# Decoder block with routed experts: the router taken one token tile at a time, its affine folded into the router weights, three weight places of the second expert instead of one, and the w_ada sums at other points

## The diff under test

- The w_ada quarters are sent and summed at other points: four more of them before the recurrent part and the attention, four fewer behind it. The last two w_out steps are ordered so that token tile 0 is complete before tile 1, and the last step of tile 1 comes behind tile 0's router product.
- The first norm, the residual sum, the second norm, the transposes, the router product and the top-k run for each tile by itself. x is loaded again, one tile at a time, into a stage, and ScalarE permutes it into the order of the rows; the residual sum is made in that order, so the permuted normalised copy is no longer made.
- The affine is multiplied into the router weights ahead; the second norm's factor is applied to the logits and to the one-hot of the gather.
- Expert 1 has three places of its own (`ysum`, the residual's buffer, the transposed tokens) instead of one. The fourth part of the first gather stands inside expert 0. After the second expert pair VectorE copies x back in its old order.

```diff
-        late_sum = [wide[:, :], slot4[:, 1024:2048]] + 3 * [wide[:, :], RT[:, TKC:TKC + 4, :].rearrange("p h t -> p (h t)")]
+        late_sum = [wide[:, :], slot4[:, 1024:2048], wide[:, :], RT[:, THF:THF + 4, :].rearrange("p h t -> p (h t)")] \
+            + 2 * [wide[:, :], RT[:, TKC:TKC + 4, :].rearrange("p h t -> p (h t)")]
...
+        x_stage = RT[:, THF:THF + NH, :].rearrange("p h t -> p (h t)")
+        y_square, x2_square = RN[:, 1024:1024 + BLK], RN[:, 3072:3072 + D]
+        router_s = RN[:, 1536:2112].rearrange("p (k c) -> p k c", k=KT)
+        router_a = RN[:, 2112:2752].rearrange("p (k c) -> p k c", k=KT)
+        bias_sum, bias40, bias_diag = RN[:, 2752:2788], RN[:, 2800:2840], RN[0:36, 2848:2884]
+        x2T = RT[:, 0:KT, :]
+        h2T = x2T
 
...
+        sel_rstd = part[:, 2 * NE:4 * NE].rearrange("p (t e) -> p t e", t=TT)
+        rstd2 = st[:, 40:42]
+        blocks_of = lambda w: w.rearrange("p (k c) -> p k c", c=BLK)
+        AHEAD = [blocks_of(RT[:, KT:2 * KT, :].rearrange("p a b -> p (a b)")), blocks_of(RH[:, :]),
+                 blocks_of(RT[:, 0:KT, :].rearrange("p a b -> p (a b)"))]
...
             block_half("S4", 1)
+            late(10)
+            block_half("HIa", 0)
+            late(11)
+            late(12)
+            block_half("HIa", 1)
             send("w1v", w1(a["cmp_w1_v"]))
-            block_half("HIa", 0)
-            late(9)
             wait(sp, "products", 8)
             send("w1k", w1(a["cmp_w1_k"]))
-            block_half("HIa", 1)
-            late(10)
+            late(13)
             block_half("HIb", 0)
+            late(14)
...
+            out_half(2, 0)
+            late(28)
+            late(29)
+            late(30)
+            late(31)
+            out_half(3, 0)
             out_half(2, 1)
-            late(25)
-            late(26)
...
-            for s in (2, 3, 1, 0, 4, 5):
+            for s in (1, 0, 2, 4, 3, 5):
                 wait(sp, f"freed{s}", len(SLOT_LOADS[s]))
                 sp.dma_start(dst_of(s), expert_halves(0)[s]).then_inc(sig(f"expert_landed{s}").sem, 16)
             used(sp, ("out", 3, 1))
-            sp.dma_start(ysum.rearrange("p t d -> p (t d)"), expert_halves(1)[0]).then_inc(sig("ahead_landed").sem, 16)
-
-            def expert_rest(e):
-
-                for s, src in enumerate(expert_halves(e)):
-                    if s:
-                        wait(sp, "expert_used", (e - 1) * HB + (s + 1))
-                        sp.dma_start(dst_of(s), src).then_inc(sig(f"expert_landed{s}").sem, 16)
-
-            wait(sp, "expert_used", 1)
-            sp.dma_start(dst_of(0), expert_halves(2)[0]).then_inc(sig("expert_landed0").sem, 16)
-            expert_rest(1)
-            expert_rest(2)
+            wait(sp, "rows_sent", 16 * 8)
+            wait(sp, "x_permuted1")
+            ahead = [w.rearrange("p k c -> p (k c)") for w in AHEAD]
+            sp.dma_start(ahead[0], expert_halves(1)[0]).then_inc(sig("ahead_landed0").sem, 16)
+            wait(sp, "x2_ready", 8)
+            sp.dma_start(ahead[1], expert_halves(1)[1]).then_inc(sig("ahead_landed1").sem, 16)
+            wait(sp, "logits1")
+            sp.dma_start(ahead[2], expert_halves(1)[2]).then_inc(sig("ahead_landed2").sem, 16)
+
+            def next_piece(e, s, used_of):
+
+                wait(sp, "expert_used", used_of * HB + (s + 1))
+                sp.dma_start(dst_of(s), expert_halves(e)[s]).then_inc(sig(f"expert_landed{s}").sem, 16)
+
+            for s in range(HB):
+                next_piece(2 if s < 3 else 1, s, 0)
+            for s in range(3, HB):
+                next_piece(2, s, 1)
             with sp.Fori(3, NE) as e:
-                wait(sp, "expert_used", (e - 1) * HB + 1)
-                sp.dma_start(dst_of(0), expert_halves(e)[0]).then_inc(sig("expert_landed0").sem, 16)
-                expert_rest(e)
+                for s in range(HB):
+                    next_piece(e, s, e - 1)
 
 
             wait(sp, "flag_ready")
...
+            X2_BANKS = [5, 6, 0, 5, 6, 0, 1, 5]
+
+            def x2_transposed(tt):
+
+                for c in range(4):
+                    wait(pe, "x2_ready", 4 * tt + c + 1)
+                    if tt == 0 and c == 1:
+                        wait(pe, "bias_copied")
+                    if tt == 0 and c == 3:
+                        wait(pe, "x2T_act", 1)
+                    if tt == 1 and c < 2:
+                        wait(pe, "x2T_act", 4)
+                    if tt == 1 and c == 2:
+                        wait(pe, "y_copied", 7)
+                    for j in range(4):
+                        k = 4 * c + j
+                        last = tr(bank[X2_BANKS[4 * tt + c]][:, j * P:(j + 1) * P], x_t[:, tt, k * P:(k + 1) * P], ident)
+                    last.then_inc(sig("x2_T").sem, 1)
+
+            def logits(tt):
+
+                if tt == 0:
+                    wait(pe, "y_copied", 6)
+                else:
+                    wait(pe, "logits_read", 1)
+                for c in range(4):
+                    if tt == 0 or c < 2:
+                        wait(pe, "x2T_act", 4 * tt + c + 1)
+                    else:
+                        wait(pe, "x2T_dve", c - 1)
+                    for k in range(4 * c, 4 * c + 4):
+                        last = mm(bank[2][:, 64 * tt:64 * tt + 40], x2T[:, k, tt * P:(tt + 1) * P], router_a[:, k, :],
+                                  start=k == 0, stop=k == KT - 1)
+                inc(last, f"logits{tt}")
 
             wait(pe, "exps", 2 * NH)
             wait(pe, "probsT_copied1", NH)
             out_steps(0, 0)
             wait(pe, "probsT_copied0", NH)
             wait(pe, "gate_taken", 4)
-            late_row(4, bank[7][:, 0:S])
...
+            wait(pe, "rows_taken", 7)
+            late_row(7, bank[7][:, 0:S])
+            out_steps(3, 0, (0,))
+            wait(pe, "rows_taken", 8)
+            out_steps(3, 0, (1,))
+            out_steps(2, 1, (0,))
+            out_steps(3, 1, (0,))
+            out_steps(2, 1, (1,))
+            wait(pe, "y_copied", 4)
+            wait(pe, "router_folded")
+            mm(bank[6][:, 0:36], ones[:, :], bias_sum, start=True, stop=False)
+            inc(mm(bank[6][:, 0:36], ones[0:36, :], bias_diag, start=False, stop=True), "router_bias")
+            x2_transposed(0)
+            logits(0)
+            out_steps(3, 1, (1,))
+            x2_transposed(1)
+            logits(1)
             wait(pe, "y_copied", 2)
-            late_row(6, bank[3][:, 0:S])
-            out_steps(3, 1)
...
+            def gather_part(n, m):
+
+                if m >= 3:
+                    pe.wait_ge(sig("gathered_used").sem, (n - 1) * 4 + 1)
+                elif not isinstance(n, int):
+                    pe.wait_ge(sig("gathered_used").sem, (n - 1) * 4)
+                for k in range(4 * m, 4 * m + 4):
+                    for tt in range(TT):
+                        last = mm(bank[GB[m % 3]][:, (k % 4) * P:(k % 4 + 1) * P], x_t[:, tt, k * P:(k + 1) * P],
+                                  onehot[:, tt, :], start=tt == 0, stop=tt == TT - 1)
...
+            for m in range(3):
+                gather_part(1, m)
+            wait(pe, "y_copied", 8)
...
+                        if k == 4 and first:
+                            gather_part(1, 3)
...
+                wait(act, f"x_again{tt}", 16)
+                do(fn(by_rows(x_t[:, tt, :]), in_rows(x_stage), ACT.Copy), sig(f"x_permuted{tt}"))
+            do(fn(st[:, 43:44], ones[:, 0:1], ACT.Sqrt))
...
+            y_squares(0, 0)
+            y_squares(0, 1)
+            send_row(6, bank[7][:, 0:S])
+            y_squares(1, 0)
+            y_squares(1, 1)
+            send_row(7, bank[7][:, 0:S])
+            y_squares(2, 0)
+            y_squares(3, 0)
+            second_norm(0)
+            x2_squares(0)
+            y_squares(2, 1)
             wait(act, "rows_sent", 16 * 8)
-            for m in range(0, 8, 2):
-                wait(act, "x2_T", m + 1)
-                for k in (2 * m, 2 * m + 1):
-                    do(fn(h2T[:, k, :], bank[1 + m % 4][:, (k % 2) * S:(k % 2 + 1) * S], ACT.Identity, bias=aff[:, 3, k:k + 1],
-                          scale=aff[:, 2, k:k + 1]), sig("x2_copied0") if k % 2 else None)
+            x2T_copies(0, range(4))
+            y_squares(3, 1)
+            second_norm(1)
+            x2T_copies(1, range(2))
...
+            wait(pool, "rec_squares")
+            pool.dma_start(x_stage, a["x"][0:P, :]).then_inc(sig("x_again0").sem, 16)
...
+            wait(pool, "x_permuted0")
+            pool.dma_start(x_stage, a["x"][P:2 * P, :]).then_inc(sig("x_again1").sem, 16)
...
+                q = slice(32 * n, 32 * n + 32)
+                do(tt_op(by_rows(y[:, tt, :])[:, :, q].rearrange("p b q -> p q b"),
+                         bank[OUT_BANKS[n][tt]][:, :].rearrange("p (q b) -> p q b", b=KB),
+                         RG[:, 0, n * BLK:(n + 1) * BLK].rearrange("p (q b) -> p q b", b=KB), ALU.mult), sig("y_copied"))
...
```

(127 more changed lines are left out.)

326 lines of the change are left out of this document (136 added, 190 removed).

## The computation

```python
x = x + gt1 * rmsnorm(y, g_post_mix)              # y = mixed @ w_out
h = rmsnorm(x, g_pre_ffn) * (1.0 + sc2) + sh2     # the "affine" of the second half
lg = h @ w_group + b_group                        # 4 groups
le = h @ w_router + b_router                      # 32 experts in 4 groups of 8
# best group of lg; the best 2 experts of that group in le; softmax weights of both
for e in range(32):
    hid = silu(h @ w_gate[e]) * (h @ w_up[e])     # w_gate, w_up: 2048 x 512
    y2 += (hid * weight[:, e]) @ w_down[e]        # w_down: 512 x 2048
x = x + gt2 * rmsnorm(y2, g_post_ffn)
```

## The kernel as it stood

| | before |
|---|---|
| time, median of 3 runs | 1618.26 us (1617.37 to 1618.91) |
| time of the profiled execution | 1616.58 us |
| span of the profiled execution | 1614.5 us |
| TensorE busy | 1508.3 us (93%) |
| VectorE busy | 667.6 us (41%) |
| ScalarE busy | 227.9 us (14%) |
| DMA traffic | 589.90 MB, mean 365 GB/s |
| expert gate/up products (L953) | 446.9 us busy, 2032 matmuls |
| expert down products (L980) | 228.5 us busy, 1024 matmuls |

### Its profile

How to read it: one execution, slowest core, us unless ns; L and a number is a source line. 1 busy time by engine, 2 the same in 40 slices (tenths; PEclk the granted TensorE clock), 3 DMA queues, 4 the chain that set the end, 5 groups by cost and what they waited for, 6 DMA issues and landing times.

```text
span 1614.5 us, 19259 instructions
## 1 busy us (share of the span) xinstructions
PE 1508.3 (93%) x7824; PEld 850.7 (53%) x7824; DVE 667.6 (41%) x1188; ACT 227.9 (14%) x439; POOL 33.7 (2%) x55
## 2 busy tenths in 40 slices
PE   4898999999999996699999999999999999999996
PEld 2787888865555443454554455455455444444542
DVE  1664556754777674422322323223232232232323
ACT  2000311111232004010110100110111011011012
POOL 2000000000001000000000000000000000000001
PEclk9898999999999998899999999999999999999999
DMA  9999186776888998299999999999999999999993
GB/s 360 380 361 386 62 310 249 277 271 251 313 313 306 378 367 356 108 424 415 429 428 429 429 428 429 428 429 428 429 429 429 429 429 429 428 429 429 429 427 161
DMA packets 97789, 589.90 MB, mean 365 GB/s; under 512 B 5440, under 2 KB 7968, under 8 KB 72400
## 3 DMA queue, kind: packets, MB, share of 16 engines
q1 hardware_dynamic: 95376, 580.93, 88.5%
q0 software_dynamic: 1696, 5.66, 1.0%
q10 hardware_dynamic: 672, 2.66, 0.4%
HBM read 587.07 MB, written 2.16 MB: 365 GB/s over the span
## 4 chain that ended last, share of the span: by engine, by line
PE 82%; DMA 10%; DVE 3%; SPq 2%; issue 1%; ACT 1%; ACTq 0%; DVEq 0%
PE bank L953 25%; PE bank L980 12%; PE bank L913 7%; PE bank L845 7%; DMA ring<-in_w_up 7%; PE bank L601 5%; PE bank L930 5%; PE bank L635 3%; PE bank L564 3%; PE bank L803 3%; DMA ring<-in_w_ada 2%; SPq L349 2%; PE bank L614 2%; PE bank L617 2%; DMA RX<-in_x 1%
## 5 line engine op out<-in xcount | busy, mean ns | idle before, releaser
L953 PE MATMUL bank<-ring,RN 128*64 128x512 f32 x2032 | 446.9, 592 | 2.9 <-DMA ring<-in_w_up 1.5
L953 PEld LDWEIGHTS bank<-ring,RN 128*64 128x64 f32 x2032 | 173.9, 137 | 264.3 <-issue 262.8
L980 PE MATMUL bank<-ring,RN 128*64 128x512 f32 x1024 | 228.5, 598 | 16.6 <-issue 16.6
L1873 DVE TENSOR_TENSOR RN<-bank,RN 64x512 f32<-64x512 f32 x32 | 22.2, 693 | 388.6 <-ACT RN L1256 388.6
L980 PEld LDWEIGHTS bank<-ring,RN 128*64 128x64 f32 x1024 | 85.0, 137 | 138.0 <-issue 138.0
L1880 DVE COPY RG<-bank 64x512 f32<-64x512 f32 x64 | 44.1, 689 | 233.9 <-PE bank L980 233.5
L913 PEld LDWEIGHTS bank<-RN,RH 128*128 128x128 f32 x1024 | 117.2, 194 | 13.7 <-issue 12.2
L913 PE MATMUL bank<-RN,RH 128*128 128x128 f32 x1024 | 120.3, 279 | 1.4 <-DVE RN L1816 1.4
L930 PE MATMUL bank<-RG,RN 128*128 128x512 f32 x256 | 114.1, 599 | 1.6 <-DVE RG L1880 1.6
L564 PE MATMUL bank<-RH,ring 128*128 128x256 f32 x448 | 106.8, 404 | 7.4 <-ACT RH L1061 7.4
L845 PE MATMUL bank<-ring,RT 128*128 128x512 f32 x256 | 111.1, 594 | 0.8 <-DVE RT L1704 0.8
(11 more groups left out here) (339 smaller groups left out, 1090.7 us busy)
## 6 DMA issues: line engine op xcount, KB each, us to landing
ring<-in_w_up SPq DMA_DIRECT2D x64, 2048.0 KB, 18.3
ring<-in_w_down SPq DMA_DIRECT2D x64, 2048.0 KB, 14.3
ring<-in_w_gate SPq DMA_DIRECT2D x63, 2048.0 KB, 14.2
ring<-in_w_ada SPq DMA_DIRECT2D x32, 2048.0 KB, 12.9
ring<-in_w_in SPq DMA_DIRECT2D x19, 2048.0 KB, 9.1
ring<-in_w_ada SPq DMA_DIRECT2D x32, 1024.0 KB, 14.9
ring<-in_w_out SPq DMA_DIRECT2D x8, 2048.0 KB, 12.1
ring<-in_w_in SPq DMA_DIRECT2D x8, 1792.0 KB, 13.1
```

Source lines behind the costliest of these rows:

```text
L953: last = mm(bank[0][64 * s:64 * s + 64, :], tokT[:, k, q * CAP:(q + 1) * CAP], w[:, k % 8, :], start=k == 0, stop=k == KT - 1, skip_group_ ...
L980: last = mm(bank[2 + n % 2][64 * (n // 2):64 * (n // 2) + 64, :], hidT[:, k * CAP:(k + 1) * CAP], wdn[:, n * BLK:(n + 1) * BLK], start=k = ...
```

## Expected

The serial path from the last w_out product to the first expert was taken to bound the kernel. The gather starting 17.1 us earlier plus 1.5 us more gave 18.6 us; 1600 us was predicted, range 1591 to 1611 us.

## On the chip

About level: a run takes 0.43% less time than it did.

The changed kernel takes 1611.01 us (median of five runs, 1610.59 to 1613.04) against 1618.26 us (five runs too, 1617.37 to 1620.11): a ratio of 0.9957, 95% interval 0.9942 to 0.9972, or 7.25 us faster. 18.3 us were forecast. The profiled execution was the slowest of the five (1613.04 us); its span is 1610.9 us, 3.6 us under the span before.

A forecast was written before the change was run, and what follows sets the result against it.

The forecast's parts named there:

- the forecast 18.6: Routing stage: gather starts 17.1 us earlier, plus 1.5 us from the gather quarter inside expert 0 and its dropped token wait.
- The expert loop gives back neither time nor waits and shifts with its start: Expert loop: TensorE busy 196.36 of 200 us, DMA full at 428 GB/s; an earlier start carries through; chance of faster 0.91.
- The two extra places bring nothing after the start: Expert 1's pieces: slots still wait for release, DMA stays near-equal limit at 4.9 us a piece; places only supply earlier start.
- Most of the router product's 3.67 us goes under the remaining w_out products: Routing: tile 0's share moves under about 14 us of remaining products, taking most of 3.67 us off the path.
- the moment of 634.3 us: Routing: the second logits were to end then, after the last product at 627.5 us.
- Four w_ada quarters move, at no cost, to where VectorE and DMA have room: Four w_ada quarters of 5.25 us each move to where VectorE and DMA have room; no cost entered in the total.
- The way to slower that was named: Sums delay scan and attention, or x's second load delays squares and last sums: 21 us exposed, about 1621 us; slower 0.05.
- About 5.5 us of stall before tile 0's router product: Routing: an added stall of about 5.5 us, because ScalarE makes the squares ahead of its copies.

## Review

### Why the prediction was right and wrong

Main cause. The kernel became faster because the routing behind the last w_out product is shorter: 19.4 us instead of 36.1 us to the first gather. The permuted copy, the residual sum and squares of tile 0, the copies with the affine, the biased and transposed logits and half of the top-k have left that path. It became only 7.25 us faster (3.05 us in a later group of runs), where 18.3 us were forecast, because three things were not in the sum. The new places of the w_ada sums cost 4.7 to 6.5 us ahead of w_out. The router product of tile 0 went ahead of the last w_out step in full, 3.5 us. And TensorE's clock fell to half behind its stalls; keeping it up with unread products gave back 7.2 us.

The moments, in us:

| | before | forecast | changed | changed, with fillers |
|---|---|---|---|---|
| input projection's first block starts | 187.1 | | 184.2 | 184.6 |
| w_out starts | 506.8 | 506.8 | 510.4 | 510.7 |
| last w_out product ends | 621.8 | 627.5 | 635.1 | 635.3 |
| router product of the last tile ends | 647.0 | 634.3 | 648.3 | 645.0 |
| one-hot ready, gather starts | 657.9 | 640.8 | 654.5 | 650.5 |
| gate/up of expert 0 end | 682.5 | 663.9 | 679.5 | 672.6 |
| down of expert 0 end | 694.0 | | 689.3 | 682.4 |
| end of the span | 1614.5 | | 1610.9 | 1605.0 |

(663.9 is 682.5 less the forecast 18.6; the column with fillers comes from the later group of runs. The forecast names no start of w_out; 506.8 is where it stands if moving the sums costs nothing.)

In this profile the gather starts 13.7 us after its forecast moment. 3.6 us of this is the start of w_out. About 4 us lie within w_out: tile 0's router product, 3.5 us, and a last step that took 8.65 us at a granted clock that was 0.66 at its start (6.96 us in another profile of the same kernel), less a stall that was 0.9 us shorter than forecast. 6.5 us lie between the last w_out product and the end of tile 1's router product, 13.3 us where the forecast had 6.8 us; 3.2 of them are the router product at half clock. Top-k, ranks and one-hot behind it took 0.3 us less than forecast.

- The expert loop gives back neither time nor waits and shifts with its start, and the kernel becomes faster: right. From the end of expert 0's down products to the end of the span it is 920.5 us before, 921.6 after, 922.6 with fillers. With the new w_ada places alone the kernel was 6.6 us slower, though up to 3.5 us of that were a send order that only this kernel had; so the gain comes from the rest of the change, and as the extra expert places bring nothing (next point), from the routing by tile.
- "The two extra places bring nothing after the start": right. With one place instead of three the kernel took 1613.59 us, 0.9960 of the kernel before, against 0.9957 with three. A slot is sent only when the expert before has freed it, so the two pieces carried ahead come back as idle DMA between 700 and 720 us (240 GB/s instead of 422).
- Most of the router product's 3.67 us goes under the remaining w_out products: this step failed, and with it the moment of 634.3 us. Nothing went under: router product and w_out products are both TensorE's, and in the chain one follows the other, 3.50 us from 622.9 us and then the last step from 626.4 us. Each tile has 32 matmuls with 128 stationary columns, now the tokens, and 40 moving ones: 3.50 us, 109 ns each, at full clock. Before, 32 matmuls with 36 stationary and 256 moving columns served both tiles in 3.67 us. The product is paid in full twice: tile 0's delays the last w_out step, tile 1's is on the path anyway. The Trainium skill has a rule that fits in "TensorE: Matmul & The Clock Gate", section "LDWEIGHTS (loading the stationary operand)": a weight load costs by the columns of the stationary operand, about P / 1.2 ns, an estimate of 107 ns for 128 columns by that page. The trace agrees at full clock, with 109 ns a matmul, but not at half: there it is 209 ns (6.69 us for 32), and the measurement decides.
- The clock wasn't in the sum. The rows of the kernel before could have told it: its first gather took 9.09 us, and one in the expert loop takes 7.34 us. The granted clock of that kernel was 0.50 from 630 to 640 and from 655 to 660 us.

```profile
707.72 7.34 PE bank L913 x64
```

In the changed kernel the clock is 0.50 from 640 to 660 us, after TensorE had waited 3.5 us for the residual sum of tile 1. The router product costs 6.69 instead of 3.52 us there, and three quarters of the gather 8.48 instead of 5.62 us, 6.0 us for the two; tile 1's transposes and the rank products add 1.1 us. Filler products half as wide as those of w_out, in the four stalls of the routing, held the clock at 1.00 there and made the kernel 7.2 us faster than without them on the same chip (1608.04 against 1615.22 us); in a second pair, with the old w_ada places, it was 8.7 us. The size in one execution varies: the stage from w_out to the end of expert 0 took 178.9 and 173.9 us in two profiles of the changed kernel and 171.7 us with fillers. "TensorE: Matmul & The Clock Gate" of the Trainium skill, section "What's actually happening", says that the array's default is 1.2 GHz and that activity releases it. The traces agree in this stage, 0.50 behind the stall and 1.00 with the fillers in it; one fall that does not fit is told at the end.

- Four w_ada quarters move, at no cost, to where VectorE and DMA have room: this step failed as a term, which the sum put at nothing, though keeping the old places would have been worse. From 200 to 400 us VectorE was busy for 63 and 55 of 100 us before (68 and 67 now), so the mean allowed it. But the third of the small TensorE products that finish a sum stands in TensorE's order ahead of the next block, and the last quarter of its sum waited for DMA, so TensorE waited 3.2 us near 337 us, and the clock was 0.69 in the 5 us behind. From the first block of the input projection to w_out it is 319.7 us in the kernel before, 326.1 to 326.3 us in all seven profiles with the new places, and 321.4 and 321.7 us with the old places put back in the changed kernel. So the places cost 4.7 us by the one comparison and 6.5 us by the other; where the 1.8 us between the two come from is open. With the old places kept and all the rest changed, the last sum held up TensorE for 7.5 us behind the mixer and the kernel was 6.1 us slower. The way to slower that was named, the sums exposed in front, did happen, with 4.7 to 6.5 of its 21 us.
- "About 5.5 us of stall before tile 0's router product": about right. It is 4.6 us from the end of the w_out step (618.3 us) to the start of the router product (622.9 us). The gains of y, now written in permuted order, take 1.03 instead of 0.69 us each, two of them on the path; that was not in the sum.
- Keeping the last w_out step behind tile 0's router product is not where the gain comes from. With that step ahead of tile 0's transposes and router product the kernel took 1615.18 us, 0.9976 of the kernel before, where the changed kernel had 0.9957 and 0.9982 in two measurements.

What stays open: the changed kernel's own spread. On one chip its ten runs lay between 1609.7 and 1617.4 us. The two shortest had a mean granted clock of 0.982 and 0.981, the others 0.974 to 0.979, and the four runs with fillers 0.983 to 0.985 with a spread of 1.6 us. That fits the clock as its cause but does not show it, as the stretch ahead of the input projection also varies, by 4.8 us between profiles, and none of the longer runs on that chip has a profile. For the same reason part of the 7.2 us that fillers gave may be chance in single executions; that two pairs show it speaks against much of it.

### What to carry to other kernels

When work is moved off a serial stage, look at what happens ahead of the moment that ends it: splitting by tile took 16.7 us from behind the last product and put 9.7 us in front of it, and the moved sums cost 4.7 to 6.5 us more ahead of that. TensorE's products hid nothing of each other here: what left the end of its path stood in front of it. Read the length of a changed stage from where it starts in each profile: the 2.9 us by which this execution was early passed for part of the effect. A product split by tile with the tokens as stationary operand costs its full number of weight loads for each tile. And a stage with short stalls on TensorE has a price twice, for the wait and for the clock behind it; some unread products that fit the stall (measure one first) brought as much here as the whole change.

### What the runs showed of the hardware

- A 128x512 f32 product took 0.86 us at full clock, one 256 columns wide 0.43 us. Fillers longer than the stalls ate what the clock gave back: 1615.43 us against 1608.04 us.
- Even with fillers the granted clock fell once: it was 0.68 from 625 to 630 us, at the start of the last w_out step, which took 8.65 us where the same kernel without fillers took 6.96 us in its second profile, at 1.00 there. TensorE had no gap just before: from 619.2 to 626.7 us it did tile 0's transposes, four fillers and 32 router products with 40 moving columns. The profile at 1.00 had a wait of 1.9 us in that place, so the wait alone does not decide it.
